# Differential-attention scores issued in pairs, one map on each half of the rows, with the four masks after them

### What is the reference?

```python
def diff_attn_block(q1, q2, k1, k2, v, t0, lam):
    qb, L, d = q1.shape[2], k1.shape[2], q1.shape[3]
    t = t0 + jnp.arange(qb)
    s = jnp.arange(L)
    mask = (s // CHUNK)[None, :] <= (t // CHUNK)[:, None]

    def probs(q, k):
        sc = jnp.einsum('bhqd,bhkd->bhqk', q, k).astype(jnp.float32) / math.sqrt(d)
        return jax.nn.softmax(jnp.where(mask, sc, -jnp.inf), axis=-1)

    attn = probs(q1, k1) - lam * probs(q2, k2)
    return jnp.einsum('bhqk,bhkd->bhqd', attn.astype(v.dtype), v)
...
        for i in range(s // Q_BLOCK):
            t0, t1 = i * Q_BLOCK, (i + 1) * Q_BLOCK
            sb_blocks.append(stick_breaking_block(q_sb[:, :, t0:t1], k_sb[:, :, :t1], v_sb[:, :, :t1], t0))
            da_blocks.append(diff_attn_block(q1[:, :, t0:t1], q2[:, :, t0:t1], k1[:, :, :t1], k2[:, :, :t1],
                                             v_da[:, :, :t1], t0, lam))
```

### What does the change do?

The four score matmuls of a head (two maps, two query blocks) are issued first, map 0 and map 1 in turn; the four mask matmuls come after all of them. The scores of the second query block are issued with `start=False` where they had `start=True`.

```diff
--- before.py
+++ after.py
@@ -622,12 +622,14 @@
 
             pe.wait_ge(s_ka, h + 1)
             pe.wait_ge(s_odt, h + 1)
+            halves = [slice(HD * mp, HD * mp + HD) for mp in range(2)]
+            for mp, r in enumerate(halves):
+                pe.matmul(ps[:, 5 + mp, 0:128], qkT_da[r, 0, 0:P], qkT_da[r, 1, 0:P], start=True, stop=True)
+            for mp, r in enumerate(halves):
+                pe.matmul(ps[:, 5 + mp, 128:384], qkT_da[r, 0, P:T], qkT_da[r, 1, :], start=False, stop=True,
+                          skip_group_check=True)
             for mp in range(2):
-                r = slice(HD * mp, HD * mp + HD)
-                pe.matmul(ps[:, 5 + mp, 0:128], qkT_da[r, 0, 0:P], qkT_da[r, 1, 0:P], start=True, stop=True)
                 pe.matmul(ps[:, 5 + mp, 0:128], ident16[:], mask16[:, 1, :], start=False, stop=True,
-                          skip_group_check=True)
-                pe.matmul(ps[:, 5 + mp, 128:384], qkT_da[r, 0, P:T], qkT_da[r, 1, :], start=True, stop=True,
                           skip_group_check=True)
                 mm = pe.matmul(ps[:, 5 + mp, 256:384], ident16[:], mask16[:, 1, :], start=False, stop=True,
                                skip_group_check=True)
```

### What did one profiled run look like?

The page is one execution under the profiler, slowest core; times in us unless marked ns, Lnnn a source line. Parts: engine busy times, 40 slices in busy tenths (PEclk is TensorE's granted clock), DMA queues, the critical chain, the costliest instruction groups (busy, mean ns, idle before and its releaser), DMA issues.

```text
span 1655.9 us, 18378 instructions
## 1 busy us (share of the span) xinstructions
PE 1253.7 (76%) x7010; PEld 765.1 (46%) x7010; DVE 537.7 (32%) x1007; ACT 408.5 (25%) x752; POOL 47.3 (3%) x66
## 2 busy tenths in 40 slices
PE   7999999999999999984665654745845746656654
PEld 6888888877877888741231211311311311212211
DVE  5655567666666675430200200200200101101003
ACT  4544445555556554410000000000000000000001
POOL 2000001010000000010000000000000000000001
PEclk9999999999999999997787887877977977868877
DMA  9645555344334656779999999999999999999993
GB/s 328 263 183 192 203 197 174 137 153 152 131 126 156 248 195 234 275 320 426 428 429 426 428 430 427 429 430 426 429 429 427 429 428 428 429 429 428 429 428 147
DMA packets 73384, 530.11 MB, mean 320 GB/s; under 512 B 4528, under 2 KB 4720, under 8 KB 49024
## 3 DMA queue, kind: packets, MB, share of 16 engines
q1 hardware_dynamic: 72432, 524.87, 78.0%
q0 software_dynamic: 912, 4.70, 0.8%
HBM read 527.46 MB, written 2.10 MB: 320 GB/s over the span
## 4 chain that ended last, share of the span: by engine, by line
PE 56%; DMA 39%; DVE 2%; SPq 1%; issue 1%; ACT 0%; DVEq 0%; ACTq 0%; POOLq 0%
DMA late<-in_w_up 25%; DMA late<-in_w_down 14%; PE ps L539 12%; PE ps L541 12%; PE ps L540 12%; PE ps L857 9%; PE ps L884 5%; SPq L441 1%; PE ps L825 1%; PE ps L630 1%; PE ps L814 1%; PE ps L529 0%; PE ps L627 0%; DMA g<-in_mix_norm_g 0%; DVE split L942 0%
## 5 line engine op out<-in xcount | busy, mean ns | idle before, releaser
L857 PE MATMUL ps<-arena,late 128*32 128x512 f32 x1776 | 272.3, 690 | 198.4 <-DMA late<-in_w_up 109.2
L942 DVE TENSOR_TENSOR split<-arena,split 128x512 fp32r<-128x512 f32 x448 | 307.4, 694 | 251.2 <-ACT split L1421 248.8
L539 PE MATMUL ps<-split 128*128 128x512 f32 x896 | 358.5, 400 | 4.6 <-DVE split L942 2.6
L541 PE MATMUL ps<-split 128*128 128x512 f32 x896 | 350.3, 391 | 0.0
L540 PE MATMUL ps<-split 128*128 128x512 f32 x896 | 349.4, 390 | 0.0
L1421 ACT CAST split<-arena 128x512 fp32r<-128x512 f32 x448 | 274.8, 622 | 285.9 <-PE ps L541 285.2
L884 PE MATMUL ps<-arena 128*32 128x512 f32 x896 | 148.9, 742 | 147.5 <-DMA late<-in_w_down 82.7
L857 PEld LDWEIGHTS ps<-arena,late 128*32 128x32 f32 x1776 | 72.1, 124 | 371.4 <-issue 280.7
L539 PEld LDWEIGHTS ps<-split 128*128 128x128 f32 x896 | 168.8, 188 | 39.0 <-issue 3.9
L541 PEld LDWEIGHTS ps<-split 128*128 128x128 f32 x896 | 168.5, 188 | 36.5
L540 PEld LDWEIGHTS ps<-split 128*128 128x128 f32 x896 | 169.1, 189 | 32.4
(11 more groups left out here) (252 smaller groups left out, 682.8 us busy)
## 6 DMA issues: line engine op xcount, KB each, us to landing
arena<-in_w_gate SPq DMA_DIRECT2D x63, 2048.0 KB, 19.0
arena<-in_w_down SPq DMA_DIRECT2D x56, 2048.0 KB, 20.1
arena<-in_w_up SPq DMA_DIRECT2D x46, 2048.0 KB, 17.9
arena<-in_w_in SPq DMA_DIRECT2D x39, 2048.0 KB, 7.8
late<-in_w_up SPq DMA_DIRECT2D x15, 2048.0 KB, 26.9
arena<-in_w_out SPq DMA_DIRECT2D x8, 2048.0 KB, 7.9
late<-in_w_down SPq DMA_DIRECT2D x8, 2048.0 KB, 28.2
arena<-in_w_branch_sb SPq DMA_DIRECT2D x4, 2048.0 KB, 8.4
```

Source lines behind the costliest of these rows:

```text
L539: pe.matmul(o, xH[:, kc, cols], wH[b], start=start, stop=False)
L541: mm = pe.matmul(o, xH[:, kc, cols], wL[b], start=False, stop=stop)
L857: mm = pe.matmul(ps[SLOTS * e:SLOTS * e + SLOTS, up, :], xgT[:, kc, SLOTS * e:SLOTS * e + SLOTS], expert_words(it, i, e, c), start=(kc == ...
L942: dve.tensor_tensor(wL[b], piece_of_ring(c), wH[b].bitcast(F32), ALU.subtract).then_inc(s_wl, 1)
```

### What were the times without the change?

| | |
|---|---|
| median of 3 runs | 1658.18 us (1658.02 to 1660.5) |
| profiled execution | 1657.68 us, span 1655.9 us |
| TensorE busy | 1253.7 us (76%) |
| VectorE busy | 537.7 us (32%) |
| ScalarE busy | 408.5 us (25%) |
| DMA | 530.11 MB, mean 320 GB/s |
| chain that ended last | PE 56%, DMA 39%, DVE 2% |

### What was predicted before the run?

TensorE's order of work was taken to bound the attention stretch: scores 1.36 us plus switch and masks 0.35 make a 1.7 us block, 0.9 less, 7.2 us over eight heads. Forecast 1651.5 us, range 1648 to 1657.

### What happened to the run time?

The kernel now needs 0.74% less time.

The changed kernel takes 1647.85 us (1646.52 to 1649.52, 4 runs) against 1659.34 us (1658.02 to 1661.57, 4 runs) of the kernel before: a ratio of 0.9926, 95% interval 0.9914 to 0.9939. By the ratio that is 12.3 us less; the two medians lie 11.5 us apart and the two profiled spans 11.2. The predicted time was 1651.5 us.

The account below looks back on a forecast made before the run.

Parts of the forecast that it names:

- TensorE's order of work sets the pace: Attention stretch, 282 to 511 us: TensorE busy 228.20 of 229.00 us, so one head's saving counts eight times.
- the other engines keep up: Attention stretch: VectorE and ScalarE, 143 and 128 us busy of 229, keep up, so little is lost.
- the DMA-bound expert stretch passes the gain on: Behind attention, DMA share 0.97: first loads start when TensorE frees slots, so the gain moves the end almost whole.
- The feared stall at the softmax: Attention transposes: late masks delay row maxima and softmax, about 0.5 us a head, 1662 us; slower by over 0.2%: 0.05.
- the size of one head's saving: Score block of each head: 2.60 us falls to 1.7, 0.9 less; eight heads give 7.2 us.
- The scores were put at 1.36 us: Score block: two maps on different halves, staggered by one pass, 0.2 + 0.2 + 0.32 + 0.32 + 0.32 us.
- One switch and four masks: Score block, added to the staggered scores: about 0.35 us together, for a block of 1.7 us.
- the reading behind it: 256-column half-row matmuls: the extra 0.20 us is weight loads of two passes, not hidden behind a matmul on the same rows.
- A switch was priced: Score block: mask and switch between half and whole rows, about 0.16 us; the change removes six of eight switches.
- the fallback case of the prediction: Score block without overlap: only switches go, 2.4 us, 0.2 saved per head, kernel 1656.6 us; within 0.2%: 0.22.

### Why was the prediction right in direction and too small in size?

The cause, as measured: before the change, a full-row mask matmul stood behind each of the four half-row score matmuls of a head. That had two costs. TensorE entered and left the half-row shape four times a head (four visits), at about 0.3 us each, and the two maps, which lie on different halves of the rows, never ran at the same time. The change puts all four score matmuls in one stretch: one visit, and both maps side by side. The block of scores and masks falls from 2.60 to 1.06 us in the trace, in each of the eight heads, 12.3 us together. The kernel goes from 1659.34 to 1647.85 us: 12.3 us by the ratio of 0.9926, 11.5 by the medians.

The two parts were separated on the chip:

| kernel | score block | visits | overlap | time |
|---|---|---|---|---|
| before | 2.60 us | 4 | no | 1658.65 us |
| changed order, both maps on one half | 1.71 us | 1 | no | 1653.78 us |
| maps paired, masks behind each pair | 1.37 us | 2 | yes | 1649.58 us |
| map by map, masks last | 1.07 us | 1 | yes | 1648.09 us |
| the change | 1.06 us | 1 | yes | 1647.85 us (runs of its own, beside 1659.34 before) |
| order of before, all scores on all 128 rows | 1.67 us | 0 | no | 1652.5 us |

The split that follows goes by the blocks, which are the same to 0.01 us in all eight heads of a trace; the times alone are too spread for it. The last line shows that masks among scores are cheap by themselves: on all rows the order of before takes 0.93 us less, with the same types and banks.

- **Three visits fewer: 0.89 us a head, 7.1 us in all.** 2.60 less 1.71, 0.30 a visit; the one extra visit of the third line costs 0.31. (As times, the kernel with both maps on one half is 4.9 us faster than the one before by the medians, and 6.6 by the ratio, 4.0 to 9.3.) The Trainium skill, "TensorEngine Tiling (Array Packing)", Key Properties, says that changing the tiling mode drains TensorE; the trace agrees, with 0.31 us to go in and out once, of which 0.10 lies between the last half-row pass and the mask.
- **Two maps at once: 0.65 us a head, 5.2 us in all.** 1.71 less 1.06. It is the streaming time of one whole map, 0.64 us: 0.43 for 256 columns in the chain, and half of that for 128. The same section says that different tiles can load and multiply in parallel, and the trace agrees.

**Right:** that TensorE's order of work sets the pace in the attention stretch (228.20 of 229.00 us busy), at the full clock, so that a head's saving counts eight times; that the other engines keep up; and that the DMA-bound expert stretch passes the gain on. Dense work ended 10.9 us earlier and the span 11.2. The feared stall at the softmax, with the masks last, did not come: from the first to the last head's transposes the changed kernel saves 1.56 us a head, all that the score block does.

**Wrong: the size of one head's saving, 0.9 us forecast and 1.54 measured.** Two terms of the sum were mis-sized:

- The scores were put at 1.36 us, with the two maps staggered by one pass. They take 0.86 us (from 342.99, where the first score starts, to 343.85, where the first mask does): the maps run in step, not staggered. That is 0.50 us a head or 4.0 us in all, enough by itself to carry the time below the range of 1648 to 1657.
- One switch and four masks were put at 0.35 us behind the scores. From the first mask to the next gate piece they take 0.20 (343.85 to 344.05), 0.15 less. The drain out of half rows lies ahead of the first mask, inside the 0.86.

**Wrong: the reading behind it.** A 256-column matmul on half of the rows took 0.63 us against 0.43 on all rows, and the 0.20 was put down to the weight loads of both passes, which were held not to hide behind a matmul on the same rows. With both maps on one half in one stretch, eight passes take 1.51 us, where that reading asks for about 2.1, and the first load of the 256-column scores starts at 345.12 us, before its matmul at 345.23, while the matmuls ahead still run. The loads do hide, but for one: in the kernel before, the second pass of a 256-column score starts 0.32 us after the first, and with both maps on one half the passes of 256 columns follow at 0.22. So half of the 0.20 us is the one late load of a visit and the other half the wait ahead of the mask. The Trainium skill, "TensorE: Matmul & The Clock Gate", Part 3: Packing small matmuls, says that loads overlap a running matmul only where the row group differs; this trace does not agree, and the measurement decides. The 0.20 us belongs to the visit and not to each matmul: every score before was first and last of its own visit. A switch was priced only by the time from a mask to the next score, 0.16 us with the mask in it, which is a third of what a visit costs. So the fallback case of the prediction (no overlap, 2.4 us a block, 0.2 saved) was also off; without overlap the block is 1.71 and 0.9 us is saved.

That the maps must alternate in the program in order to overlap was wrong as well. It was expected, after the result, that issuing both scores of map 0 and then both of map 1, with the masks last, would give the overlap up and make the block 1.70 us; it is 1.07 us, and the kernel takes 1648.09. It is enough that no full-row matmul stands between the scores.

### What carries over to other kernels?

At the full clock and with TensorE setting the pace, as here: put all matmuls that contract over half of the rows into one stretch, and keep full-row matmuls (masks, transposes, other products) out of it; here each extra visit cost 0.3 us of TensorE, more than the 0.21 us that a pass of 256 columns streams. Give independent half-row products different halves: here the second one was free. They wrote to different PSUM banks in every kernel; one bank for both was not tried. When a short matmul in a trace looks dearer than its columns, see what shape its neighbours have before calling it the cost of the instruction.

### What did the runs show of the hardware that was not expected?

- Half-row matmuls on different halves go ahead independently of program order: issued map by map, the third score matmul in the program started with the first (two 128-column passes at 342.14 us, the next two at 342.35), and all four 128-column passes were under way before the first 256-column pass at 342.46 us. The Trainium skill, "TensorE: Matmul & The Clock Gate", Part 3: Packing small matmuls, calls matmul starts strictly first in, first out; this trace does not agree for two halves.
- Fp32 score matmuls of two passes each overlap pass by pass: four passes of 256 columns, up to the first mask, take 0.54 us with two halves and 0.96 us on one half.
- A visit to half rows has its cost in three places: one load that is not hidden between the first two passes (they start 0.32 us apart, later ones 0.22), a wait ahead of the first full-row matmul (0.31 us after the last pass starts), and one ahead of the next half-row one (0.16 us after a mask, where it is 0.05 on all rows). That is about 0.10 us each.
- Even on all 128 rows, a bf16 mask between fp32 matmuls costs a little more than its own streaming: 0.49 us from a 256-column score behind a mask to its own mask, against 0.43 us for such a matmul behind a gate piece.
